# Moving the second token tile of the attention's value unit behind the recurrence's scan, in a two-layer hybrid decoder on one Trainium2 core

### What does this kernel compute?

```python
for layer in range(DEPTH):
    xn = _rms_norm(h, mix_norm_g[layer])
    za, zb, zc, zd = _split(xn @ w_in[layer], SEGMENTS)
    ya = _mixer_dilated(za, attn_q_norm_g[layer], attn_k_norm_g[layer], rel_bias)
    yb = _mixer_conv(zb, ...)
    yc = _mixer_rwkv7(zc, ...)
    yd = _mixer_gla(zd, ...)
    h = h + jnp.concatenate([ya, yb, yc, yd], axis=-1) @ w_out[layer]
    hn = _rms_norm(h, ffn_norm_g[layer])
    f = _swiglu(hn, ...) if layer % 2 == 0 else _moe(hn, ...)
    h = h + f
```

### Which lines change?

The second token tile of the value unit no longer stands between A's means and C_w. It is cut by k into two pieces of 12 matmuls: k chunks 0 to 3 behind the scores of tile 1, chunks 4 to 7 behind the variance. On ACT the evacuation of the value unit goes from before the copy of C_w to behind softmax(1). The rounding of D's output goes from there to before softmax(1), and the roundings of units 28 and 29 to behind the evacuation. On DVE the split of D's output goes from before the last state to behind the maxima of both score tiles. No instruction is added or taken away; the file loses and gains lines, so that line numbers shift by up to five.

```diff
@@ ACT, mixers(L) @@
                     act(sqA[n], sqA[n], ACT.Exp, scale=-0.5).then_inc(sem("A_rs"), 1)
-                z_evac(L, 22)
...
                 act(rsD, rsD, ACT.Exp, scale=-0.5).then_inc(sem("D_rs"), 1)
-                hi(e, unit(L, 28))
-                y_high(L, 0, "y_D")
-                hi(e, unit(L, 29))
...
                 act(yc2, yc2, ACT.Exp, scale=-0.5).then_inc(sem("C_rs"), 1)
+                y_high(L, 0, "y_D")
                 softmax(1)
+                z_evac(L, 22)
+                hi(e, unit(L, 28))
+                hi(e, unit(L, 29))
                 y_high(L, 1, "y_C")
@@ PE, mixers(L) @@
                     mm(bank[(1, 6)[n]][:, :], blk, sqA[n], start=True, stop=True).then_inc(sem("A_ms"), 1)
-                zs_upto(L, 22, 24, (1,))
...
                 scores(1)
+                zs_upto(L, 22, 24, (1,), range(0, 4))
                 e.wait_ge(sem("C_sq2"), L + 1)
                 mm(bank[2][:, :], blk, yc2, start=True, stop=True).then_inc(sem("C_var"), 1)
+                zs_upto(L, 22, 24, (1,), range(4, 8))
                 project(L, 0)
@@ DVE, mixers(L) @@
                 tt(alr[:, 1], alr[:, 1], two(3), ALU.add).then_inc(sem("C_qs"), 1)
-                y_low(L, 0, "y_D")
...
                 maximum(1)
+                y_low(L, 0, "y_D")
                 e.wait_ge(sem("C_sq2"), L + 1)
```

### What did one profiled run look like?

The page is one execution under the profiler, slowest core; times in us unless marked ns, Lnnn a source line. Parts: engine busy times, 40 slices in busy tenths (PEclk is TensorE's granted clock), DMA queues, the critical chain, the costliest instruction groups (busy, mean ns, idle before and its releaser), DMA issues.

```text
span 1424.7 us, 22173 instructions
## 1 busy us (share of the span) xinstructions
PE 1351.7 (95%) x7110; PEld 1131.6 (79%) x7110; DVE 1101.6 (77%) x1295; ACT 933.4 (66%) x1274; POOL 173.8 (12%) x135
## 2 busy tenths in 40 slices
PE   6989989999998998799999999999999999999996
PEld 6979768888797886688788788788787887887884
DVE  5686675555477757698898998998988988988986
ACT  5545564444364454477787778777777878777784
POOL 0099400000003991000000000000000000000000
PEclk9999999999999999799999999999999999999998
DMA  8321156555251212389999899899999898998995
GB/s 320 112 89 60 60 167 212 184 191 183 83 193 53 81 60 95 112 288 349 323 372 337 328 372 332 335 352 350 333 352 359 324 356 320 358 347 327 374 325 209
DMA packets 97523, 355.25 MB, mean 249 GB/s; under 512 B 10960, under 2 KB 11360, under 8 KB 97344
## 3 DMA queue, kind: packets, MB, share of 16 engines
q1 hardware_dynamic: 97104, 352.99, 68.9%
q0 software_dynamic: 368, 1.57, 0.3%
HBM read 352.69 MB, written 1.84 MB: 249 GB/s over the span
## 4 chain that ended last, share of the span: by engine, by line
PE 89%; DVE 8%; ACT 1%; issue 1%; DMA 0%; SPq 0%; DVEq 0%; ACTq 0%
PE bank L831 75%; PE bank L1201 2%; PE bank L1151 2%; DVE wlo L378 2%; PE bank L970 1%; PE bank L1212 1%; PE bank L961 1%; PE bank L949 1%; DVE arena L1433 1%; PE bank L823 1%; DVE xsq L1329 0%; ACT xsq L496 0%; PE bank L890 0%; DVE arena L1437 0%; DMA vec<-in_vecs 0%
## 5 line engine op out<-in xcount | busy, mean ns | idle before, releaser
L378 DVE TENSOR_TENSOR wlo<-raw,whi 128x1024 fp32r<-128x1024 f32 x464 | 569.9, 1251 | 75.0 <-ACT whi L373 70.9
L373 ACT ACTIVATE whi<-raw 128x1024 fp32r<-128x1024 f32 x464 | 488.0, 1058 | 131.9 <-PE bank L831 65.8
L831 PE MATMUL bank<-whi,xhi 128*128 128x512 f32 (+1 forms) x1008 | 400.9, 398 | 6.4 <-ACT arena L514 3.2
L831 PE MATMUL bank<-whi,xlo 128*128 128x512 f32 (+1 forms) x1008 | 388.4, 385 | 0.0
L831 PE MATMUL bank<-wlo,xhi 128*128 128x512 f32 (+1 forms) x1008 | 386.4, 383 | 0.0
L378 DVE TENSOR_TENSOR wlo<-arena,whi 128x1024 fp32r<-128x1024 f32 x200 | 243.5, 1222 | 77.3 <-ACT whi L373 75.1
L373 ACT ACTIVATE whi<-arena 128x1024 fp32r<-128x1024 f32 x200 | 210.5, 1058 | 68.8 <-PE bank L831 59.2
L831 PEld LDWEIGHTS bank<-whi,xhi 128*128 128x128 f32 x1008 | 189.9, 188 | 44.3 <-issue 8.9
L831 PEld LDWEIGHTS bank<-whi,xlo 128*128 128x128 f32 x1008 | 189.7, 188 | 39.1
L831 PEld LDWEIGHTS bank<-wlo,xhi 128*128 128x128 f32 x1008 | 190.3, 189 | 35.8 <-issue 1.7
L831 PE MATMUL bank<-whi,hthi 128*128 128x512 f32 x440 | 174.7, 397 | 8.9 <-DVE htlo L1597 8.9
(11 more groups left out here) (274 smaller groups left out, 1307.0 us busy)
## 6 DMA issues: line engine op xcount, KB each, us to landing
raw<-in_wst SPq DMA_DIRECT2D x464, 512.0 KB, 5.2
arena<-in_wst SPq DMA_DIRECT2D x200, 512.0 KB, 5.1
con<-in_cons SPq DMA_DIRECT2D x1, 1414.0 KB, 11.2
h<-in_x SPq DMA_DIRECT2D x1, 1024.0 KB, 5.1
out_h<-h SPq DMA_DIRECT2D x1, 1024.0 KB, 5.1
lor<-in_lora SPq DMA_DIRECT2D x1, 768.0 KB, 12.0
ext_dram<-arena POOLq DMA_DIRECT2D x1, 768.0 KB, 6.6
bias<-ext_dram POOLq DMA_DIRECT2D x1, 512.0 KB, 7.2
```

The lines of the kernel that those rows point to most:

```text
L373: e.activation(whi[:, n % HELD, :], landing(n), ACT.Copy).then_inc(sem("w_high"), 1)
L378: e.tensor_tensor(wlo[:, n % HELD, :], landing(n), whi[:, n % HELD, :].bitcast(F32), ALU.subtract).then_inc(sem("w_split"), 1)
L831: ins = mm(out_, a, b, start=start and n == 0, stop=stop_ and n == 2, skip_group_check=True)
```

### How long did it take before?

| | us |
|---|---|
| median of 3 runs | 1422.41 (1422.02 to 1422.86) |
| the profiled execution's own time | 1426.52 |
| its span, first to last instruction | 1424.7 |
| PE busy | 1351.7 (95%) |
| DVE busy | 1101.6 (77%) |
| ACT busy | 933.4 (66%) |
| POOL busy | 173.8 (12%) |
| mixer of layer 0, about | 0 to 202 |
| dense layer | 202 to 384 |
| mixer of layer 1, norm and routing | 384 to 603 |
| experts | 603 to 1424 |

### What happened to the run time?

Change in run time: +1.1%.

The changed kernel takes 1439.4 us (median of 4 runs, 1438.7 to 1443.8) against 1422.2 us for the kernel before in the same session: 1.2% by the medians, ratio 1.011, 95% interval 1.0077 to 1.0142. The profiled execution is at the upper end, 1443.8 us with a span of 1441.9; the one before had 1426.5 and 1424.7, so the two traces differ by 17.2 us, as the medians do (17.1). The forecast was 1435.9 us, with a range from 1429.5 to 1440.0.

A forecast was written before the change was run, and what follows sets the result against it. TensorE (PE) was taken to bound the kernel, with no slack behind the mixers. Waits 9.0, clock behind the 3.3 us gaps 3.3 and behind the front gap 1.2 summed to 13.5 us: 1435.9 us, range 1429.5 to about 1440.

The forecast's parts named there:

- the clock's term of the front gap: PE's idle 2.63 and 2.30 us before the recurrence: one fall to half clock counted, costing 1.2 us.
- waits behind the recurrence: Later first projection pair, less what comes back before the second pair: 10.13 us over both layers.
- gain in front: Mean of the recurrence starts 0.40 us earlier in layer 0 and 0.73 in layer 1.
- clock behind the 3.3 us: PE's idle 3.3 us before the first pair brings half clock in both layers, 1.65 us each.
- Front held by DVE: DVE's multiplications of q and k hold C_w's copy; only 0.25 and 0.58 of 2.88 us reach the recurrence.
- Variance later by 0.5 us, pieces 1.44 and 2.46 us: First piece moves layer 0's variance from 162.90 to 163.4; variance's mean plus second piece take 2.46 us.
- First pair held by the evacuation behind the softmax: Layer 0's first projection pair waits for ACT's evacuation behind rounding and softmax: 169.2 instead of 163.47, 5.4 us net.
- What comes back before the second pair: The 0.74 us wait before the second pair goes, and the first pair's first matmul takes 0.33 us less.
- Sum of waits: Waits of both layers net of the front gain: 4.66 us in layer 0, 4.33 in layer 1, 9.0 together.
- Fall behind the 1.68 us: Half clock after PE's 1.68 us wait before B's variance: chance one in two per layer, as in the profile.
- Rival B: Every gap falls at full price, recurrence's small matmuls at half clock: 9.0 + 4 x 1.76 = 16.0, 1438.4 us; chance 0.17.
- Rival C: Front pays fully if both q and k multiplications (L1496) take 0.94 us: 9.9 us slower, 1432.3 us; chance 0.05.

The follow-up runs named there:

- experiment 1: Kernel before without the second token tile's 24 matmuls per layer, nothing in their place, first half evacuated twice (output not right): 1426.5 us, ratio 1.0026.
- 4: Changed kernel with ACT's evacuation of the value unit moved ahead of the rounding of D's output and the second softmax: 1434.9 us.
- experiment 6: Changed kernel with DVE's multiplications of q and k moved, one behind the copy of C_w, one behind the first state: 1429.3 us, ratio 1.0032.
- 5: Changed order on ACT and DVE only, PE's second token tile back in its old place in front of C_w: 1435.6 us, ratio 1.0063.
- experiment 3: Changed kernel with the 24 matmuls repeated at their old place and three extra products behind the second piece: 1435.9 us.
- kernel 9: Kernel before with extra products in PE's existing waits, including the second level of the inversion and before B's variance: 1414.6 us, ratio 0.9939.
- 10: Changed kernel with all extra products of kernel 9, the 24 repeated matmuls and three products behind the second piece: 1423.5 us.
- experiment 2: Changed kernel with the same 24 matmuls also issued at their old place, in front of C_w: 1437.1 us.
- 7: Changed kernel with late multiplications of q and k, early evacuation and one extra product before the first pair: 1424.8 us, ratio 1.0004.
- 8: Kernel before with extra products in PE's waits, but none in the inversion's second level or before B's variance: 1421.2 us, ratio 0.9963.

### Why was the prediction right, and where it was off?

The step that failed is the clock's term of the front gap: "Of the two front gaps I count one fall, and only 1.2 us for it, between 0 and 1.76". The count was right. One of two fell, and over the three kernels with an open front gap (changed, 1 and 4) three of six, always in layer 0. The size was not: 21.53 us, where 17.27 less the predicted gain of 0.40 gives 16.87, makes 4.7 us, outside the bounds. I had taken the price from stretches of 3.4 us at half between dense matmuls. Behind this gap the clock stayed at half for 10.2 us, through nearly the whole recurrence, and 4.7 us of it were lost, so there nearly every matmul was on the path and felt the clock. Why it stayed low three times as long as between dense matmuls is open.

The terms, in us over both layers, against the two traces (the 0.40 us gained in layer 0 is taken as predicted, since the fall hides it):

| term | predicted | measured |
|---|---|---|
| waits behind the recurrence | 10.13 | 9.35 |
| gain in front | -1.13 | -1.74 |
| clock behind the 3.3 us | 3.30 | 3.24 |
| clock behind the front gap | 1.20 | 4.66 |
| not in the sum: routing, B's fall, rest | 0 | 1.69 |
| sum | 13.5 | 17.20 |

The first two terms together were 1.4 us lower than predicted, and that nearly paid for the 1.7 us that the sum did not have. So the whole error is close to the 3.5 us of the one term only because two others cancel, which is luck. So is, in part, the place inside the range: its upper end, 0.6 us above the measured median, stood for four falls at 1.76 us and for two behind B's waits, and neither happened.

Point by point:

- **What bounds the kernel.** Right: what the mixers lost came out at the end. Span 17.2 us, of which 15.5 in the two intervals.
- **Front held by DVE.** Right. Predicted gain at the transfer matrix 0.25 and 0.58 us; from A's mean to it 6.26 and 5.98 us where it was 6.62 in both, so 0.36 and 0.64. Experiment 6 shows the holder by moving it, experiment 1 that the place was worth little. At the mean of layer 1 the gain was 1.34 instead of 0.73: besides the 0.64, 0.45 came from a wait of PE for DVE's second state that was gone, and 0.24 at the third state, for which 0.15 was predicted. The wait in the kernel before, on PE:

```profile
538.64 0.68 PE L1057 MATMUL bank<-arena 128*128 128x128 f32 x4 [0.59 <-DVE arena L1505]
```

- **Variance later by 0.5 us, pieces 1.44 and 2.46 us.** Right: variance 3.66 us behind the mean against 2.62.
- **First pair held by the evacuation behind the softmax.** Right: 5.8 us from the variance predicted, 5.71 and 5.72 measured; idle 3.3 predicted, 3.27 measured; DVE idle 1.3 predicted, 1.50 measured. The holder is shown by experiments 4 and 5.
- **What comes back before the second pair.** Predicted 0.74 and 0.33, together 1.07 us; measured 1.51 (15.65 against 14.14). The weight splits were hidden.
- **Sum of waits.** The 9.0 us predicted are net of a front gain of 1.1. Without it they are 10.1, and it is this number that answers to the 9.1 us of experiment 3 and the 8.9 between kernels 9 and 10, where the repeated matmuls take the gain back. So the sum was 1 us too high, most of it because more came back before the second pair. Net of the gain measured in front, the changed kernel's waits are 7.6 us.
- **Falls behind the 3.3 us.** 1.65 us in both layers predicted, 1.64 and 1.60 measured. As a rule it holds less well than this looks: in experiment 2 layer 1 did not fall.
- **Fall behind the 1.68 us.** A chance of one in two per layer, in neither layer after, and in 3 of 20 layers over the ten traces that have this wait, so the chance was set too high. The routing's 2.8 us, which the prediction did not name, took this back.

Rival B, every gap at full price, would have been 1438.4 us, nearer than the forecast, but not by its mechanism: three gaps fell, not four, and one of them at 2.6 times the price. The Trainium skill ("TensorE: Matmul & The Clock Gate", section "HAM oscillation — how this bites in real kernels") describes a kernel in which waits of some 3 to 5 us between bursts of matmuls bring back the slow clock each time. Here five of the six waits of 3.27 us did so (changed kernel, experiments 2 and 6). Of the shorter ones in front of the recurrence, 2.3 to 2.6 us, half did. Rival C was wrong on the time of L1496 in the changed kernel. Experiment 6 shows what it rested on, that the front pays once the multiplications are out of the way. What makes them long is not shown: in its layer 0 one took 1.59 us and the other 0.74, and GpSimd's convolution ran beside both.

### What carries over to other kernels?

Before moving work off a busy engine, look at what the instruction behind it also waits for: here the next engine was 0.25 us from being last, and taking 2.88 us of matmuls out of their old place brought the next step 0.4 to 0.7 us. In an order written by hand, a small evacuation put behind a long function on its engine holds whatever needs its bank; with the new order of ACT and DVE alone PE stood still for 4.9 us per layer. And a new gap on TensorE has a second price, the clock behind it, to be sized by how long the slow level lasts and whether the matmuls in it are on the path. Cheap products laid into waits that exist anyway gave 0.6%.

### What did the runs show of the hardware that I had not expected?

- Half clock lasted 3.4, 6.8 or 10.2 us in most places, and up to 23.9 us in the norm and routing of layer 1 (changed kernel; 3.4 and 13.7 us there before, in two stretches). In the recurrence it lasted 10.2 us twice and 3.4 us once, after the same kind of gap.
- The routing has two lengths: from the norm's first transpose to the ranks about 10 us or 12.8 us, in six and three of nine traces (before, changed, experiments 1 to 7). The longer one goes with 24 us at half clock. What decides it was not tested.
- The longer PE had waited, the more often half clock followed. In the same nine traces it came with all 45 waits of 3.7 to 4.0 us, with 8 of the 16 of 2.46 to 2.60 us in the second level of the inversion, and with 3 of the 18 of 1.68 us before B's variance.
- A fall also came without a long wait in front of it. In kernels 8 and 9 the clock fell at 158 us, at the mean of the recurrence, where PE had idled 1.07 us. PE's timeline in kernel 9, where the product takes 2.08 us instead of 1.13:

```profile
157.28 0.66 PE L1084 MATMUL bank<-arena 128*128 128x64 f32 x4 [1.07 <-DVE arena L1519]
157.87 0.72 PE L1093 MATMUL bank<-xsq 64*128 64x128 f32 x8
158.72 2.08 PE L1111 MATMUL bank<-arena,con 128*128 128x512 f32 x2
```

- The clock also fell with hardly any wait. In four of the twelve traces (before, changed, experiments 6 and 10) half clock came at 24 us, in the input projection. In the 9 us ahead of it PE had stood still for 0.46 us in all; the last thing it did was eight products with 32 rows instead of 128 (L1133, 2.84 us), which are in the other eight traces as well. Stages of the kernel before:

```profile
15.00:24.00 9.00, 8.54 (x51) 6.65 (x50) 7.74 (x10) 4.78 (x8) 0.00 (x0) 1.00 0.86 286
24.00:28.00 4.00, 4.00 (x20) 3.87 (x20) 2.23 (x3) 2.76 (x5) 0.00 (x0) 0.57 0.92 330
```

So filled gaps make falls rarer, they don't exclude them. Why it fell in these places is open.
